# At most four, then at most three, expert-row gathers under way in a retrieval layer on eight cores

**Profile.** How to read it: one execution, slowest core, us unless ns; L and a number is a source line. 1 busy time by engine, 2 the same in 40 slices (tenths; PEclk the granted TensorE clock), 3 DMA queues, 4 the chain that set the end, 5 groups by cost and what they waited for, 6 DMA issues and landing times.

```text
span 779.5 us, 11276 instructions; the slowest of 8 cores (775.9 to 779.5 us)
## 1 busy us (share of the span) xinstructions
PE 589.1 (76%) x4732; PEld 378.2 (49%) x4732; DVE 362.8 (47%) x645; ACT 254.0 (33%) x444; POOL 97.9 (13%) x84
## 2 busy tenths in 40 slices
PE   4799999998999999999888655666662565544355
PEld 3687878865668887877763200002221243221112
DVE  4835481535547564754441100001158788655641
ACT  4523231341425634322332000000212598644420
POOL 1200000000000000000000000000044377433230
PEclk9899999999999999999997765555666657655555
DMA  8999999999999999999999999999999999999994
GB/s 265 341 343 338 327 347 337 343 332 331 346 342 345 318 341 340 343 330 329 337 343 343 324 345 340 345 338 335 341 339 339 338 330 342 335 335 335 337 343 153
DMA packets 36689, 258.32 MB, mean 331 GB/s; under 512 B 4563, under 2 KB 4567, under 8 KB 5763
## 3 DMA queue, kind: packets, MB, share of 16 engines
q1 hardware_dynamic: 26784, 191.77, 72.7%
q0 software_dynamic: 9664, 65.30, 24.7%
q10 hardware_dynamic: 192, 0.55, 0.3%
HBM read 260.25 MB, written 0.26 MB: 334 GB/s over the span
## 4 chain that ended last, share of the span: by engine, by line
DMA 48%; PE 38%; DVE 7%; ACT 4%; issue 3%; POOL 1%; SPq 0%; DVEq 0%; POOLq 0%
PE bank L376 21%; DMA ring_sb<-peer_v,v_rows_sb 11%; PE bank L417 7%; DMA ring_sb<-w_wo 7%; DMA ring_sb<-w_v 6%; DMA ring_sb<-w_x 5%; DMA ring_sb<-w_wqb 4%; DMA ring_sb<-w_bn 3%; DMA ring_sb<-w_wqa 3%; DMA ring_sb<-w_bs 3%; PE bank L393 3%; DMA ring_sb<-w_wink 2%; DMA ring_sb<-peer_v,expert_sb 2%; DVE ring_sb L1660 2%; ACT w_hi_sb L903 1%
## 5 line engine op out<-in xcount | busy, mean ns | idle before, releaser
L1209 DVE TENSOR_TENSOR ring_lo_sb<-ring_sb,w_hi_sb 128x2048 fp32r<-128x2048 f32 x44 | 100.8, 2291 | 171.4 <-ACT w_hi_sb L903 171.1
L903 ACT ACTIVATE w_hi_sb<-ring_sb 128x2048 fp32r<-128x2048 f32 x44 | 84.1, 1912 | 195.1 <-DMA ring_sb<-w_x 83.2
L799 PE MATMUL bank<-ring_sb,g_row_sb 128*32 128x256 f32 x496 | 55.2, 590 | 91.1 <-DMA ring_sb<-peer_v,v_rows_sb 62.2
L417 PE MATMUL bank<-ring_sb,late_sb 128*32 128x512 f32 (+1 forms) x512 | 81.1, 759 | 48.8 <-DMA ring_sb<-w_bs 16.9
L376 PEld LDWEIGHTS bank<-h_hi_sb,w_hi_sb 128*128 128x128 f32 x576 | 71.2, 191 | 36.3 <-issue 31.4
L376 PE MATMUL bank<-h_hi_sb,w_hi_sb 128*128 128x256 f32 x576 | 78.4, 289 | 8.1 <-ACT w_hi_sb L903 7.4
L1660 DVE CUSTOM_DVE_ANT_0 ring_sb<-ring_sb,kT_sb 128x2048 f32<-128x2048 f32 x32 | 73.1, 2286 | 9.7 <-DMA ring_sb<-peer_u,expert_sb 9.5
L376 PE MATMUL bank<-h_lo_sb,w_hi_sb 128*128 128x256 f32 x576 | 75.1, 284 | 0.0
L376 PE MATMUL bank<-h_hi_sb,ring_lo_sb 128*128 128x256 f32 x576 | 75.0, 283 | 0.0
L799 PEld LDWEIGHTS bank<-ring_sb,g_row_sb 128*32 128x32 f32 x496 | 17.6, 149 | 114.0 <-DMA ring_sb<-peer_v,v_rows_sb 70.3
L376 PEld LDWEIGHTS bank<-h_lo_sb,w_hi_sb 128*128 128x128 f32 x576 | 71.8, 193 | 0.0
(11 more groups left out here) (285 smaller groups left out, 633.1 us busy)
## 6 DMA issues: line engine op xcount, KB each, us to landing
ring_sb<-w_mg SPq DMA_DIRECT2D x32, 1024.0 KB, 16.8
ring_sb<-w_q SPq DMA_DIRECT2D x16, 1024.0 KB, 13.6
ring_sb<-w_z SPq DMA_DIRECT2D x16, 1024.0 KB, 19.0
ring_sb<-w_x SPq DMA_DIRECT2D x16, 1024.0 KB, 17.0
ring_sb<-w_bn SPq DMA_DIRECT2D x16, 1024.0 KB, 22.2
ring_sb<-w_bs SPq DMA_DIRECT2D x16, 1024.0 KB, 26.3
ring_sb<-w_wo SPq DMA_DIRECT2D x16, 1024.0 KB, 26.0
ring_sb<-w_v SPq DMA_DIRECT2D x8, 1024.0 KB, 22.6
```

What stands on the lines that cost most here:

```text
L417: mm = pe.matmul(b[j * OWN:(j + 1) * OWN, 0:cols], lhs(kt), w[:, at:at + cols], start=(kt == 0), stop=(kt == KT - 1 and kind not in bias_r ...
L799: mm = pe.matmul(bank[h][j * OWN:(j + 1) * OWN, 0:S].rearrange("p (q c) -> p q c", q=2), pick_ap(e), by_block[:, h, j], start=False, stop= ...
L903: return act.activation(out, x, ACT.Copy)
L1209: v.tensor_tensor(lo_ap(n), slot_ap(n), hi_of(m).bitcast(F32), ALU.subtract).then_inc(lo_ready, 1)
```

**Timings so far.**

| quantity | value |
|---|---|
| median of three runs | 780.37 us |
| span of the profiled execution (the page gives no other time for it) | 779.5 us |
| spans of the eight cores | 775.9 to 779.5 us |
| TensorE busy | 589.1 us (76%) |
| VectorE busy | 362.8 us (47%) |
| GpSimd busy | 97.9 us (13%) |
| moved by DMA | 258.32 MB, mean 331 GB/s |
| of that by the queue of the gathers | 65.30 MB in 9664 packets |
| first gather issued, last one of v issued, its last use begins | 571.5, 754.6, 770.5 us |

**Reference program.**

```python
def peer_ffn(h, w_q, sub_keys, u, v):
    q = (h @ w_q).reshape(B, S, PEER_HEADS, 2, PEER_D_KEY // 2)
    s = jnp.einsum('bshcd,hckd->bshck', q, sub_keys)
    s_top, i_top = lax.top_k(s, PEER_TOPK)                  # 16 of 128 keys, twice
    ...                                                     # 16 experts of 16,384 for each token and head
    act = gelu(einsum('btd,bthkd->bthk', hb, u[eb]))        # a row of u for each choice
    return einsum('bthk,bthkd->btd', gb * act, v[eb])       # a row of v for each choice
```

**Patch.** Two conditions are added ahead of a gather's issue. `m` is the gather's place in the list, `n` the same counted from the start of the whole stream. From m = 20 on GpSimd also waits until gather m - 4 has landed, and from m = 44 on until gather m - 3 has. So four, then three, gathers are under way at most, where the nine slots allowed up to nine before. What is gathered, its order, its slots and all other waits stay as they were. The four quarters of the last gather are issued after one such wait.

```diff
+NEAR_FROM, NEAR, NEARER_FROM, NEARER = 20, 4, 44, 3
...
                 else:
                     last_kind, last = gathers[m - SLOTS]
                     pool.wait_ge(ev("u_used" if last_kind == "u" else "v_used"), last + 1)
+                if m >= NEAR_FROM:
+                    before = n - (NEARER if m >= NEARER_FROM else NEAR)
+                    pool.wait_ge(gathered[before % SLOTS], 16 * gather_round(before))
                 if (kind, e) == ("v", EXPERTS - 1):
```

**Outcome.** The edit cost 0.73% of the run time.

The change makes the kernel slower: the ratio to the kernel before is 1.0073, with a 95% interval from 1.0052 to 1.0094. The medians of 20 runs each are 785.6 us after and 781.6 us before. The ratio leaves out the runs of both kernels in which cores of a die ran slower at a lower clock, so the loss is 4.0 us by the medians and 5.7 us by the ratio. The forecast was 779.7 us, between 777.0 and 783.5.

What follows compares the result with a forecast made beforehand. The prediction took DMA to bound the kernel where the change acts. It summed 780.4 us before, 0 from starvation and 0.7 us won at the end to 779.7 us, with 8 chances in 10 between 777.0 and 783.5.

Steps and rivals of the forecast that it cites:

- DMA bounds the stretch: From 660 to 740 us the 16 DMA engines are busy 99 to 100% of the time at 335 to 337 GB/s.
- Bytes and order stay: The 22.2 us landing time of a gather is queueing, not latency, and only queueing is removed.
- A refill takes 3 us: From a landing to the next transfer: semaphore wait and issue of 1.0 us, start of 2 us or less.
- 6.2 us of work are still queued: At three under way, two transfers remain queued at each landing, so the slowest DMA engine always has work: 0 us.
- at no cost: Engines that run ahead may fall idle, costing nothing as long as the slowest engine keeps its pace.
- the 2.0 us of imbalance at the end: Stream time lost from 764 to 770 us, as DMA share falls to 0.34; 0.7 us expected back.
- The way to the slower side: Engines ending from 764 to 770 us use up 6.2 us of queued work: 4 us, 784.4 us; slower, chance 0.25.
- The way to the faster side: Rate spreads more evenly over engines and cores for 130 us, 1 to 2% back, about 778 us; faster, chance 0.34.

**Why the prediction was wrong.**

The main cause, outright: with three gathers under way at most, DMA engines run out of work before the next gather's transfers begin. Between half and two thirds of that is because GpSimd's issue is held behind VectorE's dot product. With three at most from the twentieth gather on, the kernel took 1.9% more than before (1.6% by the medians). With the dot products cut to an eighth, the same limit cost 0.7%, and the same cut without a limit changed nothing (1.0002). With the whole computation in place, limiting each pair of issues by landings that start no dot product cost 0.4%, and by landings that start one 1.1%. In the change itself, with its last 20 gathers limited to three, the two parts were not measured apart.

- *DMA bounds the stretch, so the price of a gap is its whole length.* Right in the main. The mean rate from 700 to 760 us fell from 336 to 309 GB/s, 4.8 us of stream; with the stretch before it and the gain at the end, 3.5 us of stream are lost. The kernel lost 4.0 us by the medians, 5.7 us by the ratio.
- *Bytes and order stay; the change removes queueing only.* Right for bytes (65.30 MB both times) and queueing (landing after 9.8 us in place of 22.2). It is not all that the change moves: it also moves the moment of the issue, onto the landing of a gather.
- *A refill takes 3 us: the semaphore wait with an issue of 1.0 us, and a start of 2 us or less.* This term was mis-sized, twice. The wait was put at nothing, but from a landing to the issue that it allows, an idle GpSimd took 0.76 to 0.84 us in the kernel after (133 of 136 cases). And the issue of 1.0 us was read from the line of the v gathers alone. The line of the u gathers in the same trace has a mean of 1.5 us, and the timeline shows issues held to 2.9 us:

```profile
L892 POOL DMA_INDIRECT ring_sb<-peer_u,expert_sb x32 | 46.8, 1464 | 180.3 <-DVE expert_sb L1587 158.2
...
642.50 2.85 POOL L892 DMA_INDIRECT ring_sb<-peer_u,expert_sb  x1 [0.30 <-issue]
```

Beside that one, a dot product ran from 642.25 to 644.53 us. With up to nine gathers queued such a hold cost nothing. Tied to landings it does: the 3.1 us issue beside the 2.3 us dot product ended 0.87 us after it, and the rate came back 2.4 us later, so the refill took 6.3 us and not 3. The start was sized well, at 2 to 2.5 us. An issue that is not held makes it 0.8 + 1.0 + 2 to 2.5, some 4 us (an estimate from these readings).
- *With three under way 6.2 us of work are still queued when one lands, so the slowest engine never starves: 0 us.* This is the step that failed most. A landing is the end of the last of 16 engines, and the others have gone on into the next gathers meanwhile. The trace has one completion mark for each engine: in the kernel after they lie 1.9 us apart from first to last (mean of 61 gathers, the 45th to 60th), which leaves the first engine some 4.3 us of work (an estimate, 6.2 less 1.9). In the case followed they lie 3.3 us apart, and the rate fell 3.3 us after the landing. A held refill of 6 us is too late for most engines; an unheld one of 4 us is late for those that are furthest ahead, which fits the 0.4 to 0.7% that stayed. That the engines which run ahead may fall idle "at no cost" was wrong too, as the rate of the core as a whole went down and the end came later.
- *Some of the 2.0 us of imbalance at the end comes back, 0.7 us.* Right in kind and too small: 2.1 us came back with the change, and 1.9 us with four at most to the end. It was outweighed. With four to the end the two effects are 1.4 us lost and 1.9 us won, and the time is that of the kernel before (0.9994).
- *The way to the slower side: the engines' spread of 6 us uses up the cover, 0.2 us for each of 20 gathers, 4 us, 784.4 us.* It had the direction, and the total rate did fall, and the loss was 0.20 to 0.29 us for each of the 20 gathers. That the time came out so near is in part luck: the spread under the limit is 1.9 us and not 6 (it is 7.6 us in the kernel before, 64 gathers), and the hold of the issue, which did the rest, was not in the forecast. It was given one chance in four, and the measured 785.6 us lies outside the range. The way to the faster side, a more even rate over the 130 us of gathers, did not come: the rate fell in both halves of that stretch.

The slowest core is what is timed, and the cores were hit unequally. The median span of the mean core is 778.0 us in the 19 runs of the kernel before that were made beside the experiments and 780.4 us in the kernel after; that of the slowest core went from 779.7 to 783.7. Why one core starves more than another was not traced.

The Trainium skill has the lock in "SBUF — State Buffer", section "Who interferes with whom": an instruction of VectorE with two SBUF inputs contends with one of GpSimd that reads SBUF, and the shared ports are an exclusive lock. The trace agrees for an issue that comes second: the dot product reads two operands from SBUF and the issue reads its row numbers there, and the issue ended 0.87 and 0.88 us after the dot product in the two cases shown. It does not show the lock the other way round: a dot product that started 0.5 us into an issue took its usual 2.29 us. Which of the port's uses held the issue no run here tells.

The Trainium skill's page "DMA: Bandwidth & Descriptors", section "Anatomy of one DMA — SWDGE (gpsimd) path", states a fixed cost of about 2.0 us for each DMA issued from GpSimd, whatever its size, and puts most of it at the completion, after the last byte. The 2 to 2.5 us read here lie ahead of the first bytes, so they are another part of the way, and the measured number is the one to use for a refill; no run here took the completion apart.

What stays open: whether the 0.7% left with short dot products is all late refills. The rate from 640 to 660 us stayed low there (294 GB/s mean, 340 before, 297 with the same limit and full dot products), which alone is 2.7 us. No run took that stretch apart.

**What to carry to other kernels.**

When a limit on transfers under way is tied to landings, count the cover from the slowest engine's landing, subtract the spread of the engines, and set it against the whole refill: 0.8 us from landing to issue, the issue, and 2 to 2.5 us to the first bytes in this case. Here one more gather of 1 MB in the queue (four in place of three) was the difference between 0.7% lost and nothing lost. And look at what else the same event starts: a GpSimd gather issue that begins while VectorE's two-operand dot product runs waits for its end, so tie it to an event that starts another engine, or keep enough queued that the wait does not show. A steeper drain at the end is real, 2 us here, but a limit that buys it pays in the middle (1.4 us with four under way, 5.6 us with the change). And read every line of an instruction before its cost goes into a sum: the v gathers' line showed 1.0 us, the u gathers' line beside it 1.5 us.

**What the runs showed of the hardware.**

- A GpSimd gather issue of 0.95 to 1.0 us takes up to 3.1 us when a VectorE dot product of 2.3 us starts just ahead of it: 894 of 906 issues that began inside a dot product ended 0.8 to 0.9 us after it. An issue that starts ahead of the dot product is hardly held (144 of them, 0.1 to 0.4 us ahead, took 0.93 to 1.09 us), nor is the dot product (2.28 to 2.29 us). This pair, with three at most from the twentieth gather on and full dot products, is 0.5 us apart (1.21 us):

```profile
698.83 1.21 POOL L891 DMA_INDIRECT ring_sb<-peer_v,v_rows_sb  x1 [2.01 <-issue]
699.34 2.29 DVE L1664 CUSTOM_DVE_ANT_0 ring_sb<-ring_sb,kT_sb 128x2048 f32<-128x2048 f32 x1
```

- From a gather's landing to the start of the issue that it allows, an idle GpSimd took 0.76 to 0.84 us (133 of 136 cases in the kernel after); from the issue's end to the first bytes it is some 2 to 2.5 us.
- The 16 DMA engines of a core drift apart when up to nine gathers are queued: the completion marks of a gather lie 7.6 us apart from first to last, with four at most 2.8 us and with three 1.9 us (the 45th to 60th gather). The rate over the last stretches before the end sank as 320, 275, 207, 90 GB/s, and with four at most as 338, 323, 318, 232.
- A DMA share of 0.95 stood beside a loss of 8% in rate: from 700 to 760 us the mean share went from 0.99 to 0.95 and the rate from 336 to 309 GB/s.
